# Prompt programs of 272, 240, 176 and 112 tokens in place of four of 272, with VectorE sharing the low parts of the weights

**Profile.** How to read it: one execution, slowest core, us unless ns; L and a number is a source line. 1 busy time by engine, 2 the same in 40 slices (tenths; PEclk the granted TensorE clock), 3 DMA queues, 4 the chain that set the end, 5 groups by cost and what they waited for, 6 DMA issues and landing times. The chain is left out here.

```text
span 1101.7 us, 17983 instructions; the slowest of 8 cores (762.2 to 1101.7 us)
## 1 busy us (share of the span) xinstructions
PE 1008.2 (92%) x7382; PEld 882.9 (80%) x7382; DVE 586.8 (53%) x888; ACT 529.3 (48%) x941; POOL 585.6 (53%) x242
## 2 busy tenths in 40 slices
PE   5999999999999999999999999997878987965996
PEld 5989989988998898899889989987678954522663
DVE  7761775287358618743862775287758632300210
ACT  7455556454554746555464546557445332212110
POOL 0776766766776577567667766764455631100000
PEclk9999999999999999999999999998988999976999
DMA  7355454554456455547555564565246569777350
GB/s 272 116 177 163 164 171 146 184 173 138 152 178 169 156 172 171 142 154 188 148 170 160 171 179 137 181 174 155 87 138 227 194 251 354 246 228 264 133 189 22
DMA packets 37034, 192.57 MB, mean 175 GB/s; under 512 B 6400, under 2 KB 7616, under 8 KB 16208
## 3 DMA queue, kind: packets, MB, share of 16 engines
q1 hardware_dynamic: 36944, 191.34, 53.5%
HBM read 187.93 MB, written 3.39 MB: 174 GB/s over the span
## 5 line engine op out<-in xcount | busy, mean ns | idle before, releaser
L529 POOL TENSOR_TENSOR p_w_lo<-p_raw,p_w_hi 128x1024 fp32r<-128x1024 f32 x214 | 526.4, 2482 | 278.2 <-ACT p_w_hi L667 250.7
L98 PE MATMUL bank<-p_h_hi,p_w_hi 128*128 128x272 f32 x1360 | 401.4, 295 | 17.2 <-DVE p_w_lo L273 11.5
L100 PE MATMUL bank<-p_h_hi,p_w_lo 128*128 128x272 f32 x1360 | 395.4, 291 | 0.0
L99 PE MATMUL bank<-p_h_lo,p_w_hi 128*128 128x272 f32 x1360 | 392.9, 289 | 0.0
L667 ACT ACTIVATE p_w_hi<-p_raw 128x1024 fp32r<-128x1024 f32 x214 | 214.5, 1050 | 244.5 <-PE bank L100 215.7
L98 PEld LDWEIGHTS bank<-p_h_hi,p_w_hi 128*128 128x128 f32 x1360 | 257.8, 190 | 24.8 <-DVE p_w_lo L273 11.7
L99 PEld LDWEIGHTS bank<-p_h_lo,p_w_hi 128*128 128x128 f32 x1360 | 258.4, 190 | 0.3
L100 PEld LDWEIGHTS bank<-p_h_hi,p_w_lo 128*128 128x128 f32 x1360 | 257.6, 189 | 0.0
L836 DVE SCALAR_TENSOR_TENSOR p_cacc<-p_cbuf,p_conv_w,p_cacc 128x272 f32<-128x272 f32 x144 | 174.1, 1209 | 18.1 <-ACT p_cacc L676 14.7
L98 PE MATMUL bank<-p_y_hi,p_w_hi 128*128 128x272 f32 x448 | 134.3, 300 | 20.3 <-DVE p_y_lo L913 12.6
L100 PE MATMUL bank<-p_y_hi,p_w_lo 128*128 128x272 f32 x448 | 131.0, 293 | 0.0
(11 more groups left out here) (245 smaller groups left out, 1173.4 us busy)
## 6 DMA issues: line engine op xcount, KB each, us to landing
p_raw<-in_a_units SPq DMA_DIRECT2D x111, 1024.0 KB, 5.6
t_slab<-in_b_w_in SPq DMA_DIRECT2D x20, 1024.0 KB, 34.5
t_slab<-in_b_w_out SPq DMA_DIRECT2D x16, 1024.0 KB, 17.1
p_cumb<-cum_rows SPq DMA_DIRECT2D x30, 272.0 KB, 6.6
t_slab<-in_q_units SPq DMA_DIRECT2D x6, 1024.0 KB, 13.8
p_raw<-in_kva_units SPq DMA_DIRECT2D x5, 1024.0 KB, 8.9
p_raw<-in_uk_units SPq DMA_DIRECT2D x4, 1024.0 KB, 11.8
t_w_uv<-in_w_uv SPq DMA_DIRECT2D x4, 1024.0 KB, 15.0
```

Of the source, the lines that this page charges most:

```text
L98: nc.tensor.matmul(out, a[0], b[0], start=start, stop=False)
L99: nc.tensor.matmul(out, a[0], b[1], start=False, stop=False)
L100: return nc.tensor.matmul(out, a[1], b[0], start=False, stop=stop)
L529: nc.gpsimd.tensor_tensor(w_lo[u % 2][:, c], raw[u % 2][:, c], w_hi[u % 2][:, c].bitcast(F32), ALU.subtract).then_inc(lo_done, 1)
```

**Starting point.**

| | before |
|---|---|
| time, median of 3 runs | 1105.23 us (1078.5 to 1109.34) |
| span of the profiled execution, its slowest core (0) | 1101.7 us |
| spans of the other prompt cores (2, 4, 6) | 1085.0, 1059.1, 1067.8 us |
| spans of the sample cores (1, 3, 5, 7) | 764.3, 766.0, 762.2, 790.1 us |
| busy on core 0: TensorE, VectorE, ScalarE, GpSimd | 1008.2, 586.8, 529.3, 585.6 us |
| attention turns and output of core 0, in the chain | 1001 to 1092 us |
| mean granted TensorE clock of cores 0, 2, 4, 6 | 0.967, 0.972, 0.983, 0.974 |

**Reference program.**

```python
def reference(...):
    ...
    for i in range(N_A_LAYERS):                       # 1 layer
        xp, cp, sp = mamba_layer(xp, conv0, ssm0, *w, segs_p)
        xs, cs, ss = mamba_layer(xs, state_conv[i], state_ssm[i], *w, segs_s)
    ...
    kv_p = mla_kv_side(xp, kv_norm, w_kv_a, kv_a_norm, cos_p, sin_p)
    r_p = key_inv_rms(kv_p, w_uk)
    for j in range(N_B_LAYERS):                       # 1 layer
        qp, gp = mla_query(xp, b_norm[j], b_w_in[j], b_q_a_norm[j], b_w_q[j], b_q_norm[j], k_norm, cos_p, sin_p)
        op = mla_prompt_attention(qp, kv_p, r_p, w_uk, w_uv)
        xp = mla_out(xp, op, gp, b_w_out[j])
    ...
    return (xp[:, N_META:], xs, ssm_prompt, conv_prompt, kv_p, ssm_sample, conv_sample, kv_sample)
```

**Change tried.** The prompt programs get a `Part`: the number of tokens, how often the queries stand on the partitions (`spans`), the queries in one set, the first query of each set, whether it stores the state, the convolution rows and the keys (`whole`), and whether VectorE shares the low parts. Core 0 runs part a, core 2 part d, core 4 part b and core 6 part c. The attention loop runs `16 / spans` turns, so four in part a and eight in the others; part d goes through queries, gates, attention and output twice. Only part a makes the outputs that need all tokens. The picking of the core's queries by four masked multiply-adds becomes a copy at a fixed place. The sample program is the same.

```diff
-CORES, PROMPT_CORE, SAMPLE_CORE = 8, 0, 1
+CORES, SAMPLE_ROLE = 8, 4
+PROMPT_CORES = (0, 3, 1, 2)
...
-SLICES = 4
-Q = SEQ // SLICES
-PAIRED_HEADS = MLA_HEADS // 2
...
+        self.turns = MLA_HEADS // spans
+        self.pitch = P // spans
+        self.tiles = -(-tok // P)
...
+PARTS = (Part("a", 272, 4, 32, (224,), True, True), Part("b", 240, 2, 64, (160,), False, True),
+         Part("c", 176, 2, 64, (96,), False, True), Part("d", 112, 2, 64, (0, 32), False, True))
...
-            pool.wait_ge(lo_done, 2)
+            pool.wait_ge(lo_done[1], 1)
             pool.wait_ge(entry.added, entry.ADDS)
             for u in range(2, LAST_UNIT + 1):
                 for n, c in enumerate(HALVES):
+                    if n and part.low_on_vector:
+                        continue
                     pool.wait_ge(hi_done, 2 * (u - 2) + n + 1)
-                    nc.gpsimd.tensor_tensor(w_lo[u % 2][:, c], raw[u % 2][:, c], w_hi[u % 2][:, c].bitcast(F32), ALU.subtract).then_inc(lo_done, 1)
+                    nc.gpsimd.tensor_tensor(w_lo[u % 2][:, c], raw[u % 2][:, c], w_hi[u % 2][:, c].bitcast(F32), ALU.subtract).then_inc(lo_done[n], 1)
...
+            def low(u):
+                if not part.low_on_vector or u > LAST_UNIT:
+                    return
+                c = HALVES[1]
+                dve.wait_ge(hi_done, 2 * (u - 2) + 2)
+                nc.vector.tensor_tensor(w_lo[u % 2][:, c], raw[u % 2][:, c], w_hi[u % 2][:, c].bitcast(F32), ALU.subtract).then_inc(lo_done[1], 1)
...
                 for k in range(IN_UNITS if g else 0):
                     if k:
                         evac(*of_g[k - 1])
                     elif g == 1:
                         evac("z", 0, PAIRS - 1)
+                    low(unit_at(g) + k + 1)
                     heads(g - 1, k)
                     if 5 <= k < 9:
                         conv(g, k - 5)
...
                     if g:
                         add_out(g - 1, c)
+                        if c % 4 == 0:
+                            low(unit_at(g) + IN_UNITS + c // 4 + 1)
...
-                for c in range(2):
-                    for half in range(2):
-                        at = half * 1024 + c * 512
-                        last = nc.tensor.matmul(YB[c][group(half), :], m["ogT"][:, j, group(g)], slab[i % RING_N][:, at:at + 512], start=n == 0, stop=n == O_SLABS - 1)
+                    for c in range(BANKS):
+                        for part_ in range(SPANS):
+                            w = part_ * WIDTH + c * 512
+                            last = nc.tensor.matmul(YB[c][group(part_), :], m["ogT"][:, j, group(g)], slab[i % RING_N][:, w:w + 512], start=k == 0, stop=k == O_SLABS - 1)
...
+            attention(0, first, False)
+            for n in range(1, len(SETS)):
...
+                latents_in(n)
...
+                queries(n, q)
...
+                attention(n, q, True)
```

More of the change, by code:

```diff
@@ L49, with __init__ @@
 ROW = LATENT + ROPE
-SLICES = 4
-Q = SEQ // SLICES
-PAIRED_HEADS = MLA_HEADS // 2
 SBUF_START, SBUF_END = 16512, 229344
+class Part:
+    def __init__(self, name, tok, spans, q, sets, whole, low_on_vector):
+        self.name, self.tok, self.spans, self.q, self.sets, self.whole, self.low_on_vector = name, tok, spans, q, sets, whole, low_on_vector
+        self.turns = MLA_HEADS // spans
+        self.pitch = P // spans
+        self.tiles = -(-tok // P)
+        self.at = tuple(P * t for t in range(self.tiles)) + (tok,)
+        self.n = tuple(self.at[t + 1] - self.at[t] for t in range(self.tiles))
+        self.rest = self.n[-1]
+        at = [0]
+        for t in range(self.tiles):
+            at.append(at[-1] + tok - self.at[t])
+        self.pair_at, self.pair_n = tuple(at), at[-1]
+        self.full, self.left = slice(0, at[-2]), slice(at[-2], at[-1])
+        self.tail = slice(0, self.rest)
+        self.cb = 3 + tok
+PARTS = (Part("a", 272, 4, 32, (224,), True, True), Part("b", 240, 2, 64, (160,), False, True),
+         Part("c", 176, 2, 64, (96,), False, True), Part("d", 112, 2, 64, (0, 32), False, True))
 class Space:
@@ L137, in prompt_memory @@
         put(name, [P, PAIRS, TOK], F32R)
+    n = Space(nc, m["y_at"])
+    for name in ("narrow_hi", "narrow_lo"):
+        m[name] = n(f"p{part.name}_{name}", [P, KT * HD], F32R)
+    s.at = max(s.at, n.at)
     m["layer_at"] = s.at
@@ L142, in prompt_memory @@
     put("conv_b", [P, GROUPS, CONV_BLK])
-    for k in range(2):
+    for k in range(2 * part.whole):
         put(f"conv_new{k}", [P, CONV_BLK, 3])
@@ L362, in turned_back @@
         for n, name in enumerate(("dt_n", "cum_n", "wp_n")):
[L363 to L367, removed]
+            dve.wait_ge(self.t_done, self.part.tiles * (n + 1))
+            for t in range(self.part.tiles):
+                self.nc.vector.tensor_copy(self.m[name][0:self.part.n[t], t, :],
+                                           self.TURNED[n][0:self.part.n[t], t * HEADS:(t + 1) * HEADS]).then_inc(self.t_out, 1)
+        dve.wait_ge(self.t_out, 3 * self.part.tiles)
     def project(self, pe, halfway):
@@ L464, in unit @@
                 else:
-                    sp.wait_ge(lo_done, 2 * (u - 2))
+                    for half in range(2):
+                        sp.wait_ge(lo_done[half], u - 2)
                 sp.dma_start(raw[u % 2][:], d["a_units"][u]).then_inc(raw_in[u % 2], 16)
@@ L513, in _ @@
                         last_group_in()
-                    if n == 1:
+                    if n == 1 and WHOLE:
                         conv_out(g)
[L516 to L519, removed]
+            if WHOLE:
+                sp_out(LAST)
+                for k in range(2):
+                    sp.wait_ge(conv_stored[k], 16 * (GROUPS // 2))
+                    sp.wait_ge(sp_stored[k], 16 * (GROUPS // 2))
         @block.gpsimd
         def _(pool):
-            pool.wait_ge(lo_done, 2)
+            pool.wait_ge(lo_done[1], 1)
             pool.wait_ge(entry.added, entry.ADDS)
@@ L590, in b_and_c @@
                 xn_out.wait(pe, g, 0)
-                sp_evac.wait(pe, g - 1, 0)
[L592 to L596, removed]
+                for t in range(NT):
+                    bank, at_ = CB_OF[t]
+                    last = nc.tensor.matmul(bank[0:TILE_N[t], at_:at_ + TOK - TILE_AT[t]], xc[:, xB, TILE_AT[t]:TILE_AT[t + 1]], xc[:, xC, TILE_AT[t]:TOK], start=True, stop=True)
+                    if t in (0, NT - 1):
+                        last.then_inc(cb_done.sem, 1)
+                if not WHOLE:
+                    return
+                sp_evac.wait(pe, g - 1, 0)
+                for t in range(NT):
                     last = nc.tensor.transpose(BN[0:TILE_N[t], t * STATE:(t + 1) * STATE], xc[:, xB, TILE_AT[t]:TILE_AT[t + 1]], m["ident"][:])
@@ L602, in pair_y @@
                 if p == 0:
[L603 removed]
+                    xn_out.wait(pe, g, NT - 1)
                 else:
@@ L606, in pair_y @@
                 mix_done.wait(pe, g, 2 * p + 1)
-                for t in range(3):
+                for t in range(NT):
                     k = TILE_N[t]
@@ L616, in prompt_state @@
                 bn_out.wait(pe, g, 1)
-                xn_out.wait(pe, g, 2)
-                for t in range(3):
-                    last = nc.tensor.matmul(BN[:, :], m["b_n"][0:TILE_N[t], t, :], m["xwp"][0:TILE_N[t], t, :], start=t == 0, stop=t == 2)
+                xn_out.wait(pe, g, NT - 1)
+                for t in range(NT):
+                    last = nc.tensor.matmul(BN[:, :], m["b_n"][0:TILE_N[t], t, :], m["xwp"][0:TILE_N[t], t, :], start=t == 0, stop=t == NT - 1)
                 last.then_inc(sp_done.sem, 1)
@@ L953, in start @@
                     cb_back(g)
-                if c == 12:
+                if c == 12 and WHOLE:
                     b_back(g)
@@ L998, in _ @@
                     evac(*of_g[4])
+                    low(6)
                     conv(0, 3)
@@ L1037, with tail_memory @@
 SLABS = O0 + O_SLABS
-LATE_SLABS = 2
-def tail_memory(nc, m):
+def tail_memory(nc, part, m):
     t = dict(m)
+    TOK, NT, Q, TURNS, SPANS = part.tok, part.tiles, part.q, part.turns, part.spans
     def region(at, end, tensors):
@@ L1066, in tail_memory @@
+    region(m["y_last_at"], m["layer_at"], [("rk", [P, TURNS, TOK])])
+    of_sets = [(f"{name}_{n}", shape) for n in range(len(part.sets)) for name, shape in (
+        ("cos_q", [P, ROPE]), ("sin_q", [P, ROPE]), ("att_mask", [P, TOK]), ("x_q", [P, KT, Q]), ("hb", [P, KT, Q]), ("rs_two", [P, SPANS, Q]), ("rs_q", [P, 1]))]
     work = region(m["layer_at"], SBUF_END, [
-        ("rot", [P, P]), ("sel", [P, SLICES]), ("mla_gain", [P, 2, LT]), ("qk_gain", [P, 4]), ("same", [P, P]),
-        ("cos_q", [P, ROPE]), ("sin_q", [P, ROPE]), ("att_mask", [P, TOK]), ("lat_kr", [P, LT + 1, TOK]), ("rows_n", [P, 3, ROW]),
@@ L1077, in tail_memory @@
-    places = [max(ends) + k * SLAB * 4 for k in range(ring)] + [late + k * SLAB * 4 for k in range(LATE_SLABS)]
```

(158 more changed lines are left out.)

768 lines of the change are left out of this document (403 added, 365 removed).

**Predicted.** TensorE's 272-column matmuls bound the Mamba layers, slab waits the tail. Core 0's 1101.7 us minus 12 to 20, minus 16, plus 10, minus some 15 gave 1061 to 1069, the cleanest core's basis 1042; taken 1053, range 1024 to 1088.

**Outcome.** The kernel became much slower: a median of 1564.98 us (1539.34 to 1570.58, 6 runs) against 1103.85 us (1078.5 to 1110.93, 6 runs) of the kernel before beside it.

A forecast was written before the change was run, and what follows sets the result against it.

The forecast's parts named there:

- should end earlier: Prompt cores with 240, 176 and 112 tokens: claimed to finish before the 272-token core, which alone sets the end; no separate size.
- VectorE's low parts: Weight low parts on core 0: VectorE takes 107 halves at about 1.2 us, adding 10 us of TensorE waits.
- attention in four turns: Core 0's tail: four attention turns in place of eight, 64 us for 80, saving 16 us.
- earlier slabs: Core 0's tail: weight slabs arrive faster, at 321 GB/s in place of 246, saving 12 to 20 us.
- steadier waits: Core 0's tail: steadier waits were to save some 15 us.
- the rate rises when the others are past their slabs: Tail weight loads: core 0's slabs arrive after the other cores' slabs, so 12.3 MB at 321 GB/s take 38 us.
- case for a slower kernel: Mamba units: VectorE's low parts hold TensorE 1 us in each of 112, tail gains little: 1120 us; slower 0.08.

**Why the prediction was wrong.**

- **The main cause.** The prediction said that the cores with 240, 176 and 112 tokens "should end earlier", so that the 272-token core alone sets the end. That step held for the 240-token core (992.2 us) and failed for the other two. TensorE's granted clock on the 112-token core fell to 0.50 at 86 us, after a pause of 3.26 us, and stayed there for some 1150 us; on the 176-token core it was near 0.5 for most of the Mamba layer. The spans were 1537.6 and 1379.3 us. Streaming 224 and 240 columns in place of 112 and 176, with all else the same, cut them to 1117.0 and 1015.8 us and the kernel from about 1565 to 1135.61 us. That clock is the main cause: by the medians it is some 430 of the 461 us that the kernel lost.
- **The saving that wasn't there.** The prediction took fewer tokens for less time without pricing it. Even at the higher level a narrow matmul started every 0.111 us against 0.132 for 272 columns: 59% fewer columns for 16% less time. The weight loads rather than the moving columns set the pace: matmuls of 176 columns started as far apart as those of 112, each 0.111 us at the higher level (359 in 39.81 us) and each 0.21 at the lower, and where the weights had 64 columns in place of 128, the 112-column matmuls came each 0.11 us even at the lower level. With the columns doubled to 224 one still started in each 0.119 us of busy time (2377 in 281.77 us, from 300 to 600 us). The Trainium skill, TensorE: Matmul & The Clock Gate, section "LDWEIGHTS (loading the stationary operand)", gives the time of a load as its columns over 1.2, an estimate of 107 ns for 128 columns; the trace agrees at the higher level with 111 ns, but at the lower it shows 213, so the load slows with the clock.
- **VectorE's low parts.** The prediction added 10 us of TensorE waits for the low parts of weights that VectorE took over from GpSimd. That term was mis-sized: it was 44 us on core 0. A low part was taken at 1.2 us; beside GpSimd it took 2.5, and with GpSimd making both halves again on that core the 44 us were gone (span 1079.4 in place of 1122.2 us in the profiled runs). The direction, and the reason given for it (in order, behind ScalarE, in loaded blocks), held.
- **The tail of core 0.** The prediction saved 28 to 36 us by attention in four turns and earlier slabs, and 15 more by steadier waits. It won 25 us. The four turns did take less time, 38 us in the chain, but the chain then ends on a slab of b_w_out, a 1 MB piece of the last weights, with a wait of 37.39 us: TensorE got ahead of its weights. The premise that the rate rises when the others are past their slabs is not borne out: core 0 moved 266 GB/s from 900 to 1000 us, when two of the other three prompt cores drew under 100 each. With 240 tokens on those two cores they drew 221 and 290, and the same program of core 0 moved 348 and had a tail of 225 us in place of 262, in the one run of it.
- **The prediction's case for a slower kernel** named 1120 us, by 1 us of new wait in each unit. It is nearly what core 0 did (1120.3), and 445 us short of the kernel: it looked at the same core as the forecast did.
- **What the rows held.** The tail of the kernel before had a granted clock of 0.81 from 950 to 1000 us, with TensorE busy for 37.72 us. It was read as a cost of that stretch, not as a warning that the clock is a result of what TensorE is given. The Trainium skill, TensorE: Matmul & The Clock Gate, section "Why this matters for your kernels", advises for matmuls with a thin M, here few tokens, to loop over the contraction without a break or to pad. The loop was already so, and padding is what the run with 224 columns did; this case's trace agrees on the padding, with a mean clock of 0.904 against 0.608 on that core.

What stays open: the four-way split did not win even with the clock back (1.0354 times). With the padding, the core with two query sets and the 272-token core with VectorE's low parts both end near 1120 us. A version without either wasn't tried, nor was one without the pauses. That the clock holds at 112 columns with no pause is shown only for stretches of about 50 us, and why the slabs of core 0 came faster in one run than in another is not known.

**What to carry to other kernels.**

Cutting a matmul's moving columns does not cut its time once weight loads set the pace, and it can cost the clock: read the granted clock of every core, and price narrow matmuls at both levels before splitting work by tokens. Where columns are nearly free (0.119 us a matmul with 224, 0.111 with 112), pad them; surplus columns that nobody reads turned 1565 into 1136 us. Don't give VectorE the other half of what GpSimd does at the same moment when both read two operands from SBUF: they take turns, and all that is queued behind on VectorE waits as well.

**What the runs showed of the hardware.**

- A stream of 112-column matmuls on 128-column weights kept the granted clock that it had: 1.00 from 50 to 80 us, and 0.50 from 90 to 1240 us, with pauses of 0.3 to 1.53 us in it. Where 16 matmuls of 512 columns were put ahead of each group, those (5.66 us) brought it up, and it went down behind a pause of 0.55 us. The same pause (0.57 us) with 224 columns did not bring it down.
- Moving columns alone don't tell it: the same 112 columns on 64-column weights, one matmul each 0.11 us, ran from 43.4 us on, and at 48.9 us the clock rose.
- A profile's clock column can say 1.00 ahead of the first change on record while the matmuls go at the lower pace (0.211 us each from 23 to 43 us): check it against their spacing.
- The share of busy time says nothing of this: 299.40 of 300 us busy at clock 0.50 was the slowest TensorE of all, and 281.77 of 300 at 0.95 the better one, with 69% more matmuls.
- The pace of weight load and matmul together went from 0.111 to 0.213 us with the clock, a factor of 1.92, so loads that bound the pace are nearly halved in speed as the matmuls are.
